# Attention inserted twice per half value tile, keys projected before values, and other last down tiles, in a two-layer decoder trunk

## What was changed

All query and key tiles are projected first, with their turns two at a time, then the six value tiles; all eight pairs of heads have scores, softmax and turns inserted at two places of each of the last nine half value tiles, and the values of pairs 4 to 7 come between the first output steps. Early keys are kept in the half of the value area that is written last. The slot order of the second mixture changes, and one slot is awaited by the last turn instead of the last values. The last four down tiles of a layer hold one row of k for four experts (two tiles) and both remaining rows for half of the columns (two tiles); the first half of the output is then combined before the last tile. The norm before the attention is split over ScalarE and VectorE without its table step, the first projection waits for its rows two at a time, and the choice of experts has fewer steps.

```diff
-MOE_ORDER = ((6, 7, 0, 1, 2, 8, 4, 3, 5, 9), (5, 6, 3, 0, 2, 7, 8, 4, 1, 9))
+MOE_ORDER = ((6, 7, 0, 1, 2, 8, 4, 3, 5, 9), (6, 2, 5, 7, 8, 3, 0, 4, 1, 9))
...
-                act.wait_ge(s_h, H_DONE[i])
-                act.wait_ge(m[0]["over"]["h_added"], 4 * overflow_blocks(act, 0) + 1)
+                act.wait_ge(s_h, H_DONE[i] - 1)
+                act.wait_ge(m[0]["over"]["h_added"], 4 * overflow + 1)
             nc.scalar.activation(hn[:, 0, :], h[:, 0, :], ACT.Square, accum_out=stat[:, 0, 0:1]).then_inc(s_sq, 1)
-            if i > 0:
-                nc.scalar.activation(root_of_no_use[0:1, i:i + 1], h[0:1, 0, 0:1], ACT.Sqrt, scale=0.0)
...
-        def norm_dve(dve, chain, i):
+            act.wait_ge(s_nrstd, i // 2 + 1)
+            nc.scalar.mul(hn[:, 0, :], h[:, 0, :], stat[:, 1, 0:1]).then_inc(s_hn, 1)
...
-                dve.wait_ge(s_sq, TT * i + 1)
+                dve.wait_ge(s_h, H_DONE[i])
+                dve.wait_ge(m[0]["over"]["h_added"], 4 * overflow + 1)
...
             dve.wait_ge(s_std, i + 1)
-            chain(nc.vector.reciprocal(stat[:, 1, 0:TT], stat[:, 2, 0:TT]))
-            for t in range(TT):
-                nc.vector.tensor_scalar(hn[:, t, :], h[:, t, :], stat[:, 1, t:t + 1], None,
-                                        ALU.mult).then_inc(s_hn, 1)
+            nc.vector.reciprocal(stat[:, 1, 0:TT], stat[:, 2, 0:TT]).then_inc(s_nrstd, 1)
+            dve.wait_ge(s_nrstd, i // 2 + 1)
+            nc.vector.tensor_scalar(hn[:, 1, :], h[:, 1, :], stat[:, 1, 1:2], None, ALU.mult).then_inc(s_hn, 1)
...
+                if j >= 2 * PER_GROUP and it == EXPERT_GROUPS - 1:
+                    here = slice(it * PER_GROUP, (it + 1) * PER_GROUP)
+                    part = j - 2 * PER_GROUP
+                    if part < 2:
+                        src, dst = last_down[layer][:, here, part, :], slot(at).rearrange("p (e c) -> p e c", e=PER_GROUP)
+                    else:
+                        dst = slot(at).rearrange("p (e k c) -> p e k c", e=PER_GROUP, k=2)
+                        for k in range(2):
+                            src = last_down[layer][:, here, 2 + k, (part - 2) * 512:(part - 1) * 512]
+                            sp.dma_start(dst[:, :, k, :], src).then_inc(s_ring[at], 16)
+                        return
+                    sp.dma_start(dst, src).then_inc(s_ring[at], 16)
...
                     sp.wait_ge(a_sc, 4 * PAIRS)
-                elif at in (SPARE_SLOT, 7, 8):
+                elif at == SPARE_SLOT:
+                    sp.wait_ge(a_tp, 3 * PAIRS)
+                elif at in (7, 8):
                     sp.wait_ge(a_o, PAIRS)
                 else:
...
-            nc.tensor.matmul(bank[4][:, 0:32], tri, A[:, 0, :], start=True, stop=True)
-            nc.tensor.matmul(bank[4][:, 32:64], ones, A[:, 0, :], start=True, stop=False)
-            nc.tensor.matmul(bank[4][:, 32:64], tri, A[:, 1, :], start=False, stop=True).then_inc(s["ranked"], 1)
+            nc.tensor.matmul(bank[4][:, 0:64], tri, rt[:, 0:64], start=True, stop=False)
+            nc.tensor.matmul(bank[4][:, 32:64], ones, A[:, 0, :], start=False, stop=True).then_inc(s["ranked"], 1)
...
                 chain(V.tensor_reduce(top, scores, AX, ALU.max))
-                chain(V.tensor_tensor(place, scores, over_last(top, n), ALU.is_ge))
-                chain(V.scalar_tensor_tensor(out=place, in0=place, scalar=-99.0, in1=over_tiles(iota[:, 0:n], n),
-                                             op0=ALU.mult, op1=ALU.add))
+                for t in range(TT):
+                    last = V.scalar_tensor_tensor(out=place[:, t, :], in0=scores[:, t, :], scalar=top[:, t:t + 1],
+                                                  in1=order[:, 0:n], op0=ALU.is_ge, op1=ALU.mult)
+                chain(last)
                 chain(V.tensor_reduce(low, place, AX, ALU.min))
-                chain(V.tensor_tensor(hot, place, over_last(low, n), ALU.is_equal))
+                chain(V.tensor_tensor(hot, place, over_last(low, n), compare))
...
-            gtop = first_max(L[:, :, 0:MG], MG, ghot)
+            others = tmp(TT, MG)
+            gtop = first_max(L[:, :, 0:MG], MG, others, ALU.not_equal)
...
-            pen = tmp(TT, MG)
-            chain(V.tensor_scalar(pen, ghot, FAR, -FAR, ALU.mult, ALU.add))
             E1 = tmp(TT, NE)
             for t in range(TT):
-                last = V.tensor_tensor(E1[:, t, :].rearrange("p (g e) -> p g e", g=MG),
-                                       L[:, t, MG:].rearrange("p (g e) -> p g e", g=MG),
-                                       pen[:, t, :].unsqueeze(2).to_broadcast([P, MG, EPG]), ALU.add)
-                chain(last)
+                last = V.scalar_tensor_tensor(out=E1[:, t, :].rearrange("p (g e) -> p g e", g=MG),
+                                              in0=others[:, t, :].unsqueeze(2).to_broadcast([P, MG, EPG]), scalar=-FAR,
+                                              in1=L[:, t, MG:].rearrange("p (g e) -> p g e", g=MG),
+                                              op0=ALU.mult, op1=ALU.add)
+            chain(last)
...
+            def last_tile(part):
+                n = first + it * MOE_TILES + 2 * PER_GROUP + part
+                pe.wait_ge(s_ring[slots_in_order[n]], 16 * loads_through(n))
+                return [slot(slots_in_order[n])[:, e * D:(e + 1) * D] for e in range(experts)]
+            if finale:
+                for k in range(2):
+                    w = last_tile(k)
+                    down(k, 0, w, 0)
+                    down(k, 1, w, 512).then_inc(s_used, 1)
+                w = last_tile(2)
+                down(2, 0, w, 0)
+                down(3, 0, w, 512).then_inc(s_used, 1)
+            else:
+                for half in range(2):
...
             pe.wait_ge(s["gselT_ready"], it + 1)
             for nh in range(2):
+                if finale and nh == 1:
+                    w = last_tile(3)
+                    down(2, 1, w, 0)
+                    down(3, 1, w, 512).then_inc(s_used, 1)
...
-            act.wait_ge(s["y_done"], it + 1)
+            if not over and it == EXPERT_GROUPS - 1:
+                tiles_done(11)
+            else:
+                act.wait_ge(s["y_done"], it + 1)
             nc.scalar.copy(m_y[0:M, 0:512], bank[4][0:M, :]).then_inc(s["y_ready"], 1)
...
-        d_k = area(7168, LATE, GROUPS, S)
+        d_k_late = area(7168, LATE, GROUPS, S)
+        v_rows = work[:, 10240:16384].rearrange("p (c half e s) -> p c half e s", c=2 * GROUPS, half=2, e=2)
...
-            xT_ready(pe, 2)
+            def rows_ready(k):
+                if k % 2 == 0:
+                    pe.wait_ge(s_xT_dve, batches_done(2, k // 2, False))
...
-                finished(project(pe, qk_bank(u), src, FIRST_QKV + i, t), i, t)
-                if u not in (0, EARLY_UNITS):
+                finished(project(pe, qk_bank(u), src, FIRST_QKV + i, t, rows_ready if u == 0 else None), i, t)
+                if u >= 2 and u % 2 == 0:
+                    turn(u - 2)
                     turn(u - 1)
...
+                    v_free(5, 0)
+                elif s == 2:
+                    pe.wait_ge(a_pT_act, 2 * PAIRS)
+                    pe.wait_ge(a_pT_dve, PAIRS)
+                elif s == 3:
+                    v_free(5, 1)
...
-            for u in range(EARLY_UNITS):
+            for u in range(UNITS):
...
-            for m_ in range(6):
+            for m_ in range(2 * N_KV):
+                pr = m_ - FIRST_ATTEND
...
-            for u in range(EARLY_UNITS, UNITS):
-                qk_unit(u)
+                    if k == 3 and m_ == 0:
+                        turn(UNITS - 2)
+                        turn(UNITS - 1)
+                    if k == 2:
+                        if 0 <= pr - 3 < LATE:
+                            values(pr - 3)
+                        if 1 <= pr <= PAIRS:
+                            turned(pr - 1, 0)
+                            turned(pr - 1, 1)
+                        if 0 <= pr < PAIRS:
+                            scores(pr, 0)
+                    if k == 5:
+                        if 1 <= pr <= PAIRS:
+                            turned(pr - 1, 2)
+                        if 0 <= pr < PAIRS:
+                            scores(pr, 1)
+                v_unit(m_ // 2, m_ % 2, attend)
             wo_step(0)
...
+            for pr in range(LATE, PAIRS):
+                values(pr)
+                wo_step(2 * (pr - LATE) + 2)
+                wo_step(2 * (pr - LATE) + 3)
+            for s in range(10, 32):
                 wo_step(s)
...
-            for u in range(EARLY_UNITS):
+            for u in range(UNITS):
                 squares(u)
...
+                root(u)
+                if u >= 2 and u % 2 == 0:
+                    keep(u - 2)
                     keep(u - 1)
...
+            for m_ in range(2 * N_KV):
+                v, t, pr = m_ // 2, m_ % 2, m_ - FIRST_ATTEND
                 split_act(act, FIRST_QKV + v_tile(v) + 1, (t,))
...
+                if m_ == 0:
```

(157 more changed lines are left out.)

184 lines of the change are left out of this document (35 added, 149 removed).

## What the kernel has to compute

```python
for layer in range(2):
    xn = rmsnorm(h, mixer_norm[layer])
    if layer == 0:
        mix = retention(xn, ret_w_in[0], ret_w_out[0])
    else:
        kv = (rmsnorm(h, kv_norm) @ w_kv).reshape(1, 256, 2, 3, 16, 64)
        k, v = head_rmsnorm(kv[:, :, 0], k_norm), kv[:, :, 1]
        q = head_rmsnorm(xn @ dil_wq, q_norm)
        # 3 groups, rates 1, 4, 16; one softmax over the three groups, 16 heads of 64
        mix = joint_softmax(q, k, v, rel_bias) @ dil_wo
    h = h + mix
    hn = rmsnorm(h, ffn_norm[layer])
    # group = argmax of 4 group logits; two best of its 8 experts; softmax gates
    for e in the two experts of a token:
        h += gate_e * ((silu(hn @ w_gate[e]) * (hn @ w_up[e])) @ w_down[e])
```

## The kernel as it stood

| what | value |
|---|---|
| time, median of 3 (lowest, highest) | 1455.77 us (1453.2, 1455.8) |
| profiled execution, time | 1453.13 us |
| profiled execution, span | 1451.2 us |
| TensorE busy | 1126.1 us (78%) |
| VectorE, ScalarE busy | 440.8 us (30%), 341.8 us (24%) |
| HBM read | 486.77 MB, 336 GB/s over the span |

### Its profile

The page is one execution under the profiler, slowest core; times in us unless marked ns, Lnnn a source line. Parts: engine busy times, 40 slices in busy tenths (PEclk is TensorE's granted clock), DMA queues, the critical chain, the costliest instruction groups (busy, mean ns, idle before and its releaser), DMA issues.

```text
span 1451.2 us, 15799 instructions
## 1 busy us (share of the span) xinstructions
PE 1126.1 (78%) x6736; PEld 688.1 (47%) x6736; DVE 440.8 (30%) x857; ACT 341.8 (24%) x561; POOL 65.2 (4%) x120
## 2 busy tenths in 40 slices
PE   6999997857668566586899999987857757576586
PEld 6986785413323132231788877766313223133231
DVE  6744535100100001001766665755100100001001
ACT  4334423001001000011655464543001011010010
POOL 2000000000000000000300051030000000000000
PEclk9999998979888798898999999998979888698888
DMA  9652479999999999999455574559999999999996
GB/s 340 211 179 108 182 288 359 418 428 429 428 427 427 428 428 428 427 426 393 118 182 181 192 176 135 178 155 429 428 429 427 427 427 429 427 428 428 427 429 274
DMA packets 68024, 489.00 MB, mean 337 GB/s; under 512 B 6032, under 2 KB 6240, under 8 KB 40816
## 3 DMA queue, kind: packets, MB, share of 16 engines
q1 hardware_dynamic: 63536, 480.52, 81.0%
q0 software_dynamic: 4000, 7.36, 2.9%
q10 hardware_dynamic: 416, 0.07, 0.0%
HBM read 486.77 MB, written 1.17 MB: 336 GB/s over the span
## 4 chain that ended last, share of the span: by engine, by line
PE 54%; DMA 39%; DVE 3%; ACT 2%; issue 1%; SPq 0%; ACTq 0%; DVEq 0%
DMA ring_more<-in_exp_down 11%; PE triple L1132 10%; PE triple L356 7%; PE triple L358 7%; PE triple L357 7%; DMA ring_rows<-in_exp_up 6%; DMA ring<-in_exp_gate 6%; DMA ring_more<-in_exp_gate 6%; DMA ring<-in_exp_up 4%; PE bank L1090 4%; DMA ring_rows<-in_exp_down 4%; PE triple L1155 3%; PE bank L1155 2%; PE bank L356 2%; PE bank L357 2%; PE bank L358 2%
## 5 line engine op out<-in xcount | busy, mean ns | idle before, releaser
L1132 PE MATMUL triple<-ring,work 128*32 128x512 f32 x1232 | 266.4, 682 | 107.6 <-DMA ring_more<-in_exp_up 42.2
L1132 PE MATMUL triple<-ring_more,work 128*32 128x512 f32 x624 | 235.4, 676 | 23.7 <-DMA ring_rows<-in_exp_up 14.1
L1132 PEld LDWEIGHTS triple<-ring,work 128*32 128x32 f32 x1232 | 70.6, 123 | 249.8 <-issue 234.8
L1250 DVE TENSOR_TENSOR work<-work,triple 128x512 f32<-128x512 f32 x16 | 11.0, 688 | 521.3 <-PE triple L1132 521.3
L1155 PE MATMUL triple<-ring,work 128*32 128x512 f32 x304 | 84.2, 801 | 90.7 <-DMA ring_more<-in_exp_down 43.8
L1090 PEld LDWEIGHTS bank<-work,hn 128*128 128x128 f32 x512 | 124.4, 334 | 40.3 <-issue 36.8
L1090 PE MATMUL bank<-work,hn 128*128 128x128 f32 x512 | 130.1, 410 | 15.4 <-DVE h L1259 12.2
L1259 DVE TENSOR_TENSOR h<-h,bank 128x512 f32<-128x512 f32 x64 | 44.0, 687 | 262.8 <-PE bank L1174 262.8
L1132 PE MATMUL triple<-ring_rows,work 128*32 128x512 f32 x192 | 104.7, 704 | 0.0
L1191 ACT ACTIVATE work<-bank,gains 128x128 f32<-128x128 f32 x128 | 36.6, 368 | 258.1 <-PE bank L1090 258.1
L338 DVE TENSOR_TENSOR lo_b<-ring,hi_b 128x2048 fp32r<-128x2048 f32 x40 | 90.2, 2286 | 19.7 <-ACT hi_b L331 19.7
(11 more groups left out here) (308 smaller groups left out, 1959.4 us busy)
## 6 DMA issues: line engine op xcount, KB each, us to landing
ring<-in_exp_gate SPq DMA_DIRECT2D x40, 2048.0 KB, 27.3
ring<-in_exp_down SPq DMA_DIRECT2D x38, 2048.0 KB, 26.1
ring<-in_exp_up SPq DMA_DIRECT2D x37, 2048.0 KB, 29.3
ring_more<-in_exp_gate SPq DMA_DIRECT2D x20, 2048.0 KB, 29.9
ring_more<-in_exp_down SPq DMA_DIRECT2D x20, 2048.0 KB, 27.4
ring_more<-in_exp_up SPq DMA_DIRECT2D x19, 2048.0 KB, 29.8
ring<-in_w_kv SPq DMA_DIRECT2D x12, 2048.0 KB, 8.8
ring<-in_ret_w_in SPq DMA_DIRECT2D x11, 2048.0 KB, 8.9
```

What stands on the lines that cost most here:

```text
L1132: last = nc.tensor.matmul(bank[2 + kind][rows, :], m_x[:, k, rows], w[e][:, kk * FF:(kk + 1) * FF], start=(k == 0), stop=(k == KD - 1))
```

## Measured

The kernel now needs 1.5% less time.

The changed kernel takes 1432.78 us (median of 4, 1430.37 to 1435.21) against 1455.57 us before: a ratio of 0.9847 (95% interval 0.9827 to 0.9867). Run once more in a later comparison it took 1433.38 against 1454.61 us, 0.9867 (0.9848 to 0.9886). The prediction was 1436 us, between 1428 and 1446.

What follows compares the result with a forecast made beforehand. Bounds: TensorE from first projection to routing, and the mixtures' weight stream at 427 to 429 GB/s. Gains 8 + 7 + 1 + 3 + 1 = 20 us gave 1436 us, 8 times in 10 between 1428 and 1446.

Steps and rivals of the forecast that it cites:

- TensorE's idle and slow time in the late attention: Late attention: idle 3.2 and 1.3 us plus 2.9 us from 0.83 clock, filled by products over nine half tiles; 7 us.
- The strongest way to the other side: Attention: 18 insertions each wait 1.5 us for VectorE or ScalarE, adding 27 us, 1463 us; slower by over 0.2%: 0.04.
- A ring that is full before the first reload: Second mixture's weight stream: slots freed earlier fill the ring before its first reload, so no backlog; 3 us gained.
- Between the layers: Last down tile's landing to next projection, 21.6 us: 11 us off by earlier combining, norm and first rows; 8 net.
- the short rows: Last two down tiles: short rows cost at most 8.8 - 4.9 us each; 3 us taken, between layers and at the end.
- the start on the first rows: First projection after the norm: starts on its first rows; part of the 11 us between the layers, not sized alone.
- The end: Program end, 12.4 us past the last landing: 4 us off by earlier combine and down products, less 3; net 1 us.
- The shorter choice: Choice of experts with fewer steps: 1 us gained, counted once.

## Review

### Why the prediction was right, and the step that was off

**The main cause: the attention spread over the value products, and the ring that fills earlier for it.** With the order of projections, the places of the attention and the slot order put back the kernel took 1443.99 us against 1453.9 for the kernel before on that chip: 9.9 us of gain are left of 21 to 23, so 11 to 13 us come from there. The largest of the waits that went is that of the scores for VectorE's row minima: 4.4 us in four places before, 0 and 0.3 us in two executions of the changed kernel, 5.3 us when put back. The prediction took 7 us for TensorE's idle and slow time in the late attention. The stretch from the first projection to the end of the output product fell by 6.5 us, though 2.2 us of new waiting at its start are in it, and grew by 7.5 us when the attention was put back. The mechanism and the size were right for the idle time. The other 2.9 of the 7 us, a granted clock of 0.83 in the kernel before, are not shown to belong to the old order: with the attention put back the clock was 1.00 in the same 20 us, and 5.35 us of idle time made the loss. The strongest way to the other side that the prediction named, 1.5 us of waiting at each of the 18 places where steps of the attention are inserted, did not come: in the changed kernel TensorE is idle for 1.4 us in all between 820 and 940 us, where these places lie. The Trainium skill, "Perfetto Trace Analysis", section Optimization Strategy, says that where the most contended engine changes over time, interleaving those regimes may help. The trace agrees: TensorE is busy for 40.00 of the 40 us from 900 to 940 in the attention of the changed kernel, and before it stood idle for 3.2 of 20 us of the late attention.

**A ring that is full before the first reload takes the backlog out of the stream: right.** The prediction took 3 us. From the first reload of layer 1 to the landing of its last up tile it is 410.0 us in the kernel before and 406.9 in the changed one, 3.1 us less. In all it is 406.6 to 407.4 us in five executions with the new slot order, and 410.0 to 412.8 in three with the old one. With the old slot order alone put back into the changed kernel the same stretch took 412.8 us, 5.9 more, and the kernel 1438.99 us (4.2 to 5.6 us more from the reload to the end). Why the order is worth more there than between the two kernels is not shown. In the changed kernel the DMA engines idle for 0.39 of 10 us, about 4 us, just before and after the first reload. So the loads are ahead there, and by this trace a still earlier start would bring nothing more; no run tried one.

**Between the layers: this is the step that failed.** The prediction took 11 us off the 21.6 us from the last landing to the first projection, less 3 us for the short rows (2 KB) of the last two down tiles, 8 us in all. Measured are 7.9 us off (the residual is ready 5.5 instead of 10.9 us after the landing, the projection starts 8.2 instead of 10.7 us after that), with 1.3 us more until the landing: 6.6 us in one execution, 5.7 in the other. Then 2.2 us are spent at the fifth row of the first projection, where TensorE waits for the second half of the split weights: the start on the first rows was partly given back there.

The sum left out two things. The first is TensorE's clock. In the kernel before, 6.1 of the 10.9 us from the landing to the residual went into the 32 products behind that landing, most of them at a granted clock of 0.50 (after 4.58 us in which TensorE stood idle). With the old down tiles put back into the changed kernel the same products ran at 1.00 and took 3.6 us (after 2.47 us of idle time), and the residual was ready 8.4 us after the landing. So 2.5 of the 5.4 us gained there came back without the new tiles.

The second is the order of work on ScalarE. The split of the first query tile stands ahead of the norm's square, and that tile landed 5.5 us after the last down tile in all five profiled executions with the new tiles. A residual that is ready sooner only meets a ScalarE that is still busy: the square started 1.9 us late. With the old down tiles put back, the square started 0.4 us before the residual was complete, and the first projection came 444.6 us after the first reload, no later than with the new ones (444.7 and 445.6). So no gain of the new tiles between the layers can be seen in the traces, in which these products ran at full clock; what the tiles save at half clock stays open. With the old tiles in layer 0 alone the median was 3.65 us above that of the changed kernel, with overlapping intervals, and the two slower of its four executions had a mean granted clock of 0.896 and 0.898 against 0.901 to 0.905 in the changed kernel. Of the 2.5 us gained from the residual to the projection, 1.5 were lost again with the old norm put back; the rest is left for the start on the first rows, which no run undid alone.

**The end: a net of 1 us was forecast, 2 to 3 us were measured.** From the landing of the last up tile to the end it was 32.2 us before, 30.2 and 29.0 after (28.6 to 29.7 in four other kernels with the new tiles in layer 1), and 32.6 with the old down tiles put back. The 3 us for short rows were too much: the forecast had taken them from a median landing time of 8.8 us, which is not a rate. The tiles of 2 KB rows ran at 383 to 389 GB/s with the queue full, against 428 for whole expert rows; two tiles of 2.1 MB then take 10.9 instead of 9.8 us, 1 us more. This slice row of the changed kernel (40 slices of 2 us from 640 us; down tiles until 677.7, query tiles after) shows both rates:

```profile
GB/s 451 442 410 426 434 426 389 399 410 410 404 401 391 386 387 387 383 388 388 387 386 389 385 384 327 209 60 0 0 0 29 98 103 99 354 278 284 270 189 178
```

The Trainium skill, "DMA: Bandwidth & Descriptors", section Specifications, puts the line rate from 512 B upward; here rows of 2 KB cost a tenth of the rate, and the measurement decides. On splitting, the Trainium skill, "Perfetto Trace Analysis", section DMA Optimizations, says that splitting a transfer may let some pieces start sooner, and that the whole task may end sooner if the DMA engines are generally idle. They were not idle here: the last two down tiles, each loaded in two pieces of 1 MB, came at the 383 to 389 GB/s above. What paid at the end of the program is that half of the output no longer waits for the last tile.

**The shorter choice** was put at 1 us, without a row for it, and shows in the traces twice, where the prediction counted it once: 0.8 us from the start of the first mixture's loads to its first reload, and 0.4 to 0.9 us from the output product to the first reload of layer 1.

The sum by the traces, from the first reload of layer 0 on, is 6.6 + 6.5 + 0.9 + 5.0 = 19 us, and 0.8 us ahead of it; 20 us were forecast. That the total fits so well is in part luck: the 6.6 us between the layers hold 2.5 us of clock that the prediction did not see and miss the gain of the new tiles that was forecast, and the end gave more than its 1 us. What the times add to that, a median gain of 21.2 to 22.8 us, lies within the spread of 4.8 us among executions of the changed kernel. Also open stays why putting back the down tiles in both layers costs 5 to 6 us by the medians and 3 in the trace of its fastest execution. The granted clock gives a hint and no more: that execution had a mean of 0.903, the three slower ones 0.897 and 0.898.

### What to carry to other kernels

Where a stretch alternates between an engine that is saturated and a chain over three engines, spread the chain over the saturated work at the distance at which its answers are ready; what is gained ahead of a bandwidth-bound stretch reaches the end only through the first reload, so read that event in the trace, and look there whether the loads are ahead or behind. A result that is made ready sooner is worth only what the next engine in line can take up at once: look at what stands ahead of it in that engine's order. Read the granted clock of a stretch before you put a price on it: what a low clock added (6.1 against 3.6 us for the same products here) can come and go without your change. Take the cost of shorter rows from a rate measured with the queue full, not from the landing time of a single load.

### What the runs showed of the hardware that was not expected

Full loads of expert rows ran at 428 GB/s, and tiles with rows of 2 KB at 383 to 389 GB/s in the same queue. The 32 products behind the last landing of layer 0 took 6.1 us in the kernel before, most of them at a granted clock of 0.50 (the level of 1.2 GHz), where TensorE had been idle for 4.58 us, and 3.6 us in two kernels with the same tiles, at 1.00 (2.4 GHz), where it had been idle for 2.47 and 2.12 us. The first stretch of the program, up to the first reload of layer 0, took 243.4 and 246.7 us in two executions of the same kernel. In the kernel with only layer 1's down tiles new, TensorE began the turns of the norm 1.4 us after their input was there, with nothing in the profile that it waited for; in the kernel with the old tiles in both layers this did not occur.
